# Three projection blocks by Strassen's seven products, and filler work in quarter units

### What is the reference?

```python
proj = h @ w_in                       # [1024 x 1024] @ [1024 x D_IN]
(fq, fk, fv, ff, mqk, mv, mi, mf, mo, hf, hq, hi, hg, gates) = jnp.split(proj, split_idx, axis=-1)
y_fox = forgetting_attention(rms(fq), rms(fk), fv, logsigmoid(ff))       # 8 heads
y_ml  = mlstm(silu(conv(mqk)), mv, mi, mf) * sigmoid(mo)                 # chunks of 128
y_hg  = hgrn2(silu(hq), hf, hi) * silu(hg)                               # 4 heads
merged = sum(sigmoid(gates)[b] * (y_b @ w_branch[b]) for b in branches)
x = x + g1 * (merged @ w_out)
x = x + g2 * moe(norm(x))             # 64 experts, 8 per token
```

### What was edited?

The blocks `mqk`, `hf` and `hq` are moved to the front of the line and computed between the key projection and the attention by seven products of half-size matrices: each block is 2 halves of 7 products of 4 matmuls, 56 in place of 64. GpSimd forms the sums of operands (four of `h`, and four more for each block's weights), ScalarE copies two products out of PSUM, VectorE does five additions in each half. The two units that ran ahead of the attention before belong to those blocks. The other 80 units stay filler, counted now in quarters of 2 matmuls, with new lists.

```diff
-        TBLOCKS = ["fv", "fq", "fk", "mqk", "mv", "mo", "hf", "hq", "hi", "hg"]
+        SBLOCKS = ["mqk", "hf", "hq"]
+        NS = len(SBLOCKS)
+        TBLOCKS = ["fv", "fq", "fk", *SBLOCKS]
...
-        FOX_FIRST, FOX_FILL = 2, ((1, 1), (1, 1, 1))
-        CONV_FILL = [2, 2, 2, 1]
-        ML_FILL, ML_LAST = [1, 2, 1], 3
-        HG_FILL = [8, 1, 1, 1, 1, 1, 1, 1, 0, 1, 1, 3]
-        FOX_HALVES = FOX_FIRST + FSTEPS // 2 * sum(sum(f) for f in FOX_FILL)
+        FOX_FIRST, FOX_FILL = 4, ((2, 1), (2, 1, 1))
+        CONV_FILL = [4, 4, 4, 2]
+        ML_FILL, ML_LAST = [2, 3, 2], 6
+        HG_FILL = [10, 2, 2, 2, 2, 2, 2, 2, 0, 2, 2, 4]
+        FOX_QUARTERS = FOX_FIRST + FSTEPS // 2 * sum(sum(f) for f in FOX_FILL)
...
+            b11, b12, b21, b22 = (hT[:, 4 * k:4 * k + 4, BW * h:BW * (h + 1)] for k, h in product(range(2), range(2)))
+            g.tensor_tensor(tf3, b22, b12, ALU.subtract).then_inc(s_tform, 1)
+            link(g.tensor_tensor(tf1, b12, b11, ALU.subtract))
...
+            def weight_forms(b):
...
+                g.tensor_tensor(wf3, a11, a21, ALU.subtract).then_inc(s_wform, 1)
+                link(g.tensor_tensor(a21, a21, a22, ALU.add))
...
-                for k in range(z * KD // 2, (z + 1) * KD // 2):
+                for k in range(z * KD // 4, (z + 1) * KD // 4):
...
-            for u in range(U_B + 2):
+            for u in range(U_B):
                 project(u)
...
+            def seven_product(x, l, r, first=True):
+                for k in range(4):
+                    mm = t.matmul(bank(x), l[:, k, :], r[:, k, :], start=first and k == 0, stop=(k == 3), skip_group_check=not first)
+                mm.then_inc(s_prod, 1)
...
+                seven_product(x, a11, b11)
+                pe.wait_ge(s_wform, WF0 + 4 * b + 1)
...
+                seven_product(z, cut(wf3), tf3)
...
+                pe.wait_ge(s_copy, CP0 + 2 * g + 1)
+                seven_product(x, a12, b21, first=False)
...
+                seven_product(y, cut(wf2), tf2)
...
+                pe.wait_ge(s_copy, CP0 + 2 * g + 2)
+                seven_product(x, a21, tf1)
+                pe.wait_ge(s_add, AD0 + 5 * g + 2)
+                seven_product(z, a22, tf4, first=False)
+                pe.wait_ge(s_wform, WF0 + 4 * b + 4)
+                pe.wait_ge(s_add, AD0 + 5 * g + 3)
+                seven_product(x, cut(wf4), b22, first=False)
+
+            for b in range(NS):
+                for c in range(2):
+                    seven(b, c)
...
+            for g in range(2 * NS):
+                x, y, z = (0, 1, 2) if g % 2 == 0 else (1, 0, 2)
...
+                link(v.tensor_tensor(u2s, p1s, bank(y), ALU.add))
+                dve.sem_inc(s_add, 1)
+                link(v.tensor_tensor(u3s, u2s, bank(z), ALU.add))
...
+                v.tensor_tensor(stg[1], u3s, bank(x), ALU.add).then_inc(s_add, 1)
...
+                v.tensor_tensor(stg[2], u2s, bank(z), ALU.add).then_inc(s_add, 1)
...
+                v.tensor_tensor(stg[3], u2s, bank(x), ALU.add).then_inc(s_add, 1)
```

More of the change, by code:

```diff
@@ L159, in layer_kernel @@
         hln = [view(8192, T)] + [hE0] * 3
+        tf1, tf4, tf2, tf3 = (view(at, 4, BW) for at in (12288, 14336, 18432, 20480))
+        wf2, wf3, wf4 = (view(at, 4, FF) for at in (16384, 17408, 22528))
+        p1s, u2s, u3s = (view(at, BW) for at in (25088, 24576, 23552))
         gt = [view(12288 + 512 * j, BW) for j in range(3)]
@@ L220, in layer_kernel @@
         past, over, items = view(12000, NV)[0:NE, :], view(12040, 4)[0:NE, :], view(12048, 3, NV)[0:NE]
-        TBLOCKS = ["fv", "fq", "fk", "mqk", "mv", "mo", "hf", "hq", "hi", "hg"]
+        SBLOCKS = ["mqk", "hf", "hq"]
+        NS = len(SBLOCKS)
+        TBLOCKS = ["fv", "fq", "fk", *SBLOCKS]
+        TBLOCKS += [n for n in ("mqk", "mv", "mo", "hf", "hq", "hi", "hg", "g0", "g1", "g2", "g3", "g4", "g5") if n not in SBLOCKS]
         NADA, NLATE = 4, 4 * D // (BW // 2)
@@ L231, in layer_kernel @@
         ADA = (0, 2, 1, 3)
-        TRANSPOSED = {3, 6, 7} | set(range(10, 16))
+        TRANSPOSED = {q for q, n in enumerate(TBLOCKS) if n in ("mqk", "hf", "hq", "g0", "g1", "g2", "g3", "g4", "g5")}
         NU, U_B = 8 * 16, 24
+        U_S = U_B + 8 * NS
         FSTEPS = FH // 2 * NT
-        FOX_FIRST, FOX_FILL = 2, ((1, 1), (1, 1, 1))
-        CONV_FILL = [2, 2, 2, 1]
-        ML_FILL, ML_LAST = [1, 2, 1], 3
-        HG_FILL = [8, 1, 1, 1, 1, 1, 1, 1, 0, 1, 1, 3]
-        FOX_HALVES = FOX_FIRST + FSTEPS // 2 * sum(sum(f) for f in FOX_FILL)
-        assert FOX_HALVES + sum(CONV_FILL) + NT * sum(ML_FILL) + ML_LAST + HH * sum(HG_FILL) == 2 * (NU - U_B - 2)
+        FOX_FIRST, FOX_FILL = 4, ((2, 1), (2, 1, 1))
[3 more added lines that the diff above has]
+        FOX_QUARTERS = FOX_FIRST + FSTEPS // 2 * sum(sum(f) for f in FOX_FILL)
+        assert FOX_QUARTERS + sum(CONV_FILL) + NT * sum(ML_FILL) + ML_LAST + HH * sum(HG_FILL) == 4 * (NU - U_S)
         fox_place = lambda n: (n // NT, NT - 1 - n % NT)
@@ L245, in layer_kernel, with unit_count @@
         fox_step = [n for n in range(FSTEPS) for _ in range(fox_chunks(n))]
-        U_C = U_B + 2 + FOX_HALVES // 2
-        assert FOX_HALVES % 2 == 0
+        U_C = U_S + FOX_QUARTERS // 4
+        assert FOX_QUARTERS % 4 == 0
+        def unit_count(u):
+            return u if u < U_B else u - 8 * NS
         def unit_bank(u):
-            return u % 2 if U_B + 2 <= u < U_C else u % 3
+            return u % 2 if U_S <= u < U_C else u % 3
         def bank_free(u):
-            if U_B + 2 <= u < U_C:
-                return max(u - 1, U_B + 2)
-            return max(u - 2, U_C) if u >= U_C else u - 2
+            n = unit_count(u)
+            if U_S <= u < U_C:
+                return max(n - 1, U_B)
+            return max(n - 2, unit_count(U_C)) if u >= U_C else n - 2
+        seven_rows = lambda b, c: [8 * b + v for v in (2 * c, 5 + 2 * c, 4 + 2 * c, 1 + 2 * c)]
+        stored = [r for b in range(NS) for c in range(2) for r in seven_rows(b, c)] + list(range(8 * NS, NU - U_B))
+        stored_as = {r: o for o, r in enumerate(stored)}
         slot = lambda b: ada3 if b == ("ada", 3) else ring[:, place[b] % 3]
         flat = lambda v: v.rearrange("p a n -> p (a n)")
-        R_MQK, R_MV, R_MO, R_HF, R_HQ, R_HI, R_HG, R_G = (8 * j for j in range(8))
+        row_of = {n: 8 * (q - 3) for q, n in enumerate(TBLOCKS) if q >= 3}
+        R_MQK, R_MV, R_MO, R_HF, R_HQ, R_HI, R_HG = (row_of[n] for n in ("mqk", "mv", "mo", "hf", "hq", "hi", "hg"))
         early = ExitStack()
@@ L324, in layer_kernel @@
                     e_T, e_red, e_idx, e_lists, e_sc, *e_w[2:], *e_v[2:]]
+        s_tform, TF0 = s_rs, 1
+        s_wform, WF0 = s_vt, 1
+        s_prod, PR0 = s_cond, 1
+        s_copy, CP0 = s_rows, 1
+        s_add, AD0 = s_er, 2
         class Chain:
@@ L349, in block_done @@
                 eng.wait_ge(s_adm, j + 1)
+            elif kind == "w" and 3 <= j < 3 + NS:
+                eng.wait_ge(s_prod, PR0 + 14 * (j - 2))
             elif kind == "w":
-                eng.wait_ge(s_pj, 8 * (j + 1))
+                eng.wait_ge(s_pj, unit_count(8 * j + 7) + 1)
             elif kind == "wb":
@@ L357, in rows_stored @@
         def rows_stored(eng, row, n):
-            for r in range(max(row, row + n - 4), row + n):
-                eng.wait_ge(s_st[r % 4], 16 * (r // 4 + 1))
+            last = {}
+            for r in range(row, row + n):
+                o = stored_as[r]
+                last[o % 4] = max(last.get(o % 4, 0), o // 4 + 1)
+            for slot_, count in sorted(last.items()):
+                eng.wait_ge(s_st[slot_], 16 * count)
         def rms_scale(link, ss, width, out_):
@@ L436, in load_block @@
                 elif kind == "w":
-                    c0 = col[TBLOCKS[j]] if j < 10 else col["gates"] + BW * (j - 10)
+                    name = TBLOCKS[j]
+                    c0 = col[name] if name in col else col["gates"] + BW * int(name[1:])
                     src = w_in[:, c0:c0 + BW].rearrange("(k p) n -> p k n", p=P)
@@ L468, in store_rows, with store_seven, load_free @@
             def store_rows(u):
-                sp.wait_ge(s_ev, u + 1)
+                sp.wait_ge(s_ev, unit_count(u) + 1)
                 sp.dma_start(proj_d[u - U_B], stg[u % 4]).then_inc(s_st[(u - U_B) % 4], 16)
[L472 to L477, removed]
+            def store_seven(g):
+                for n, row in enumerate(seven_rows(g // 2, g % 2)):
+                    if n == 0:
+                        sp.wait_ge(s_copy, CP0 + 2 * g + 2)
+                    else:
+                        sp.wait_ge(s_add, AD0 + 5 * g + 2 + n)
+                    sp.dma_start(proj_d[row], stg[n]).then_inc(s_st[n], 16)
+            def load_free(u):
+                n = nxt
+                while n < len(order) and (order[n - 3][0] == "ada" or (order[n - 3][0] == "w" and 8 * order[n - 3][1] + 7 <= u)):
+                    load_block(n)
+                    n += 1
+                return n
+            nxt = load_free(U_B)
```

(148 more changed lines are left out.)

### What did one profiled run look like?

How to read it: one execution, slowest core, us unless ns; L and a number is a source line. 1 busy time by engine, 2 the same in 40 slices (tenths; PEclk the granted TensorE clock), 3 DMA queues, 4 the chain that set the end, 5 groups by cost and what they waited for, 6 DMA issues and landing times.

```text
span 2550.3 us, 32576 instructions
## 1 busy us (share of the span) xinstructions
PE 2447.2 (96%) x8606; PEld 1200.2 (47%) x8607; DVE 1130.3 (44%) x2668; ACT 491.9 (19%) x909; POOL 639.9 (25%) x653
## 2 busy tenths in 40 slices
PE   6999999999989999999999999899999999999995
PEld 3444555555445465565444445344444444344442
DVE  3365444444546555445244666433333333333332
ACT  3311333323311314323111112200000000000000
POOL 0000000000211000000211233654635544644541
PEclk9999999999989999999999999999999999999998
DMA  9122143431724232222334313688979989989993
GB/s 274 47 50 75 64 123 92 123 112 58 190 66 91 79 79 78 86 73 75 122 110 126 110 58 128 212 266 274 312 244 364 341 277 338 361 287 342 375 305 77
DMA packets 122932, 437.50 MB, mean 172 GB/s; under 512 B 22204, under 2 KB 24460, under 8 KB 97120
## 3 DMA queue, kind: packets, MB, share of 16 engines
q1 hardware_dynamic: 78208, 306.91, 34.8%
q0 software_dynamic: 44640, 129.49, 19.0%
HBM read 369.72 MB, written 73.93 MB: 174 GB/s over the span
## 4 chain that ended last, share of the span: by engine, by line
PE 89%; DMA 5%; issue 2%; DVE 2%; ACT 1%; POOL 1%; POOLq 0%; SPq 0%; DVEq 0%; ACTq 0%
PE psum L879 34%; PE psum L1283 16%; PE psum L1333 8%; PE psum L1137 6%; PE psum L1288 4%; PE psum L1154 4%; DMA out_x<-mem,put 2%; PE psum L1094 2%; PE psum L1339 2%; PE psum L973 2%; PE psum L963 2%; PE psum L982 2%; PE psum L1198 1%; PE psum L1221 1%; DMA mem<-in_ada_w 1%
## 5 line engine op out<-in xcount | busy, mean ns | idle before, releaser
L879 PE MATMUL psum<-mem 128*128 128x512 f32 x2048 | 914.0, 597 | 2.0 <-ACT mem L1465 2.0
L879 PEld LDWEIGHTS psum<-mem 128*128 128x128 f32 x2048 | 379.7, 192 | 418.5 <-issue 417.5
L1283 PE MATMUL psum<-mem 128*128 x1008 | 447.8, 600 | 12.3 <-issue 7.3
L728 POOL DMA_INDIRECT mem<-h_d,idx x312 | 316.0, 1013 | 288.9 <-DVE idx L2427 173.5
L1283 PEld LDWEIGHTS psum<-mem 128*128 128x128 f32 x1008 | 192.4, 193 | 263.4 <-issue 262.9
L1333 PE MATMUL psum<-mem 128*128 128x512 f32 x504 | 238.1, 605 | 5.5 <-DVE mem L2382 4.6
L2405 DVE TENSOR_TENSOR mem<-mem,psum 128x256 f32<-128x256 f32 x93 | 39.2, 422 | 391.5 <-ACT mem L1722 387.1
L733 POOL DMA_INDIRECT out_x<-mem,put x93 | 141.9, 1526 | 172.6 <-issue 172.0
L1512 ACT ACTIVATE mem<-psum 128x512 f32<-128x512 f32 x128 | 75.8, 595 | 497.9 <-PE psum L879 495.1
L1137 PE MATMUL psum<-mem 128*128 128x512 f32 x384 | 165.0, 593 | 0.0
L1722 ACT ACTIVATE mem<-psum 128x256 f32<-128x256 f32 x93 | 35.6, 383 | 632.8 <-PE psum L1283 498.3
(11 more groups left out here) (380 smaller groups left out, 2376.0 us busy)
## 6 DMA issues: line engine op xcount, KB each, us to landing
mem<-in_exp_w SPq DMA_DIRECT2D x201, 1024.0 KB, 11.6
mem<-in_w_in SPq DMA_DIRECT2D x16, 2048.0 KB, 14.2
proj_d<-mem SPq DMA_DIRECT2D x104, 256.0 KB, 2.0
mem<-in_ada_w POOLq DMA_DIRECT2D x16, 1024.0 KB, 5.9
mem<-proj_d POOLq DMA_DIRECT2D x56, 256.0 KB, 3.0
mem<-proj_d POOLq DMA_DIRECT2D x20, 512.0 KB, 5.0
mem<-in_ada_w SPq DMA_DIRECT2D x4, 2048.0 KB, 19.6
mem<-in_w_branch SPq DMA_DIRECT2D x3, 2048.0 KB, 8.1
```

What stands on the lines that cost most here:

```text
L728: g.indirect_dma_start(x[:, 2 * P * n:2 * P * (n + 1)], None, h2_q, bass.IndirectOffsetOnAxis(ap=idx[:, p, j, n:n + 1], axis=0), bounds_ch ...
L879: mm = t.matmul(bank(unit_bank(u)), l, r, start=(k == 0), stop=(k == KD - 1))
L1283: return t.matmul(bank(4 + j), xgT[r][:, k, P * j:P * (j + 1)], up_piece(h, r, k), start=(k == 0), stop=(k == KD - 1))
```

### How long did it take before?

| | before |
|---|---|
| median of 3 runs | 2547.67 us |
| profiled execution, its own time | 2551.99 us |
| span of its profile | 2550.3 us |
| TensorE busy | 2447.2 us (96%) |
| VectorE busy | 1130.3 us (44%) |
| ScalarE busy | 491.9 us (19%) |
| GpSimd busy | 639.9 us (25%) |
| mean granted TensorE clock | 0.987 |

### What was expected?

TensorE, busy 96% of the span, was taken to bound the mixer. The terms -21.4 + 5 + 37.5 + 15 gave +36 us, taken as +31 us: 2579 us, range 2553 to 2597.

### What happened to the run time?

New time over old: 1.022, so slower.

| | before | after |
|---|---|---|
| median | 2548.93 us (8 runs) | 2604.3 us (8 runs, 2602.45 to 2610.77) |
| ratio after / before | | 1.022, 95% interval 1.0209 to 1.0231 |
| profiled execution, its own time / span | 2551.99 / 2550.3 us | 2606.81 / 2604.8 us |
| mean granted TensorE clock | 0.987 | 0.976 |

What follows compares the result with a forecast made beforehand.

Steps and rivals of the forecast that it cites:

- the size of the waits at the heads: HGRN head changes: shorter filler becomes TensorE waiting, 12 us at three changes and 1.5 us after the last head, 37.5 us.
- the assumption that GpSimd's operand sums hide behind TensorE's products: Seven-product blocks: GpSimd's sums and VectorE's additions hide behind products of 3.6 us each; 3 us allowed, attention included.
- The products removed: Projection: 24 of 1024 matmuls go, at 0.893 us each, so TensorE loses 21.4 us of work.
- A chain between two heads: HGRN head changes: GpSimd's load to VectorE's operands stays as long with nil slack; 13.4 us less filler becomes almost all waiting.
- Each wait brings the clock down: After each head-change wait TensorE runs at 0.50 for ten microseconds, about 5 us each, 15 us over three heads.
- The attention and the mLSTM have room: Attention steps have spare time on VectorE; 3 us allowed there with the sums, and 2 us in the mLSTM.
- The sum: Whole kernel: -21.4 + 5 + 37.5 + 15 = +36 us, taken as +31 us, giving 2579 us.
- the 5 us taken off: Whole kernel: +36 us lowered to +31 us, as the clock may hold through part of the waits.
- the clock term: HGRN heads: slow TensorE clock after the three head-change waits, 15 us.
- The strongest way to the other side: HGRN head changes: loads and ScalarE keep step with shorter filler, no wait arises, 2528 us; chance of faster 0.13.

Runs made afterwards that it cites:

- the run with both edits: The kernel after with filler put back at the HGRN heads, taken from the attention, and GpSimd's sums spread between normalisations: 2530.69 us, ratio 0.9934 to the kernel before.

### Why was the prediction right in direction and too small?

The main cause of the slowdown is the filler taken out of the HGRN heads (the projection products that are dealt out between their steps to keep TensorE busy), not the seven products. Four heads lost 55.0 us of projection work (eight units of eight matmuls), and their stretch grew from 360.4 to 367.6 us, a loss of 62.2 us. Cutting the same filler in the kernel before, with no seven-product block at all, made it 61.7 us slower (2609.96 us); putting it back in the kernel after, at the expense of the attention, made that 63 us faster (2541.51 us).

Two steps of the forecast failed. The larger failure is the size of the waits at the heads, 37.5 us, which took the chain of work between two heads to be as long as before; the chain grew at all three head changes, and the waits were 53.1 us. The other is the assumption that GpSimd's operand sums hide behind TensorE's products; they held up VectorE, and TensorE waited 12.2 us for it.

- *The products removed are worth 21.4 us.* Right. The long run of them gives 0.859 us for one, so 24 are 20.6 us, and with filler and GpSimd's sums both mended the kernel came to 2530.69 us, 17.6 us under the one before.
- *A chain between two heads does not shorten with the filler, so the filler removed there becomes waiting.* Right, and the main term. GpSimd loads the next head's gates only when the last head is finished, then ScalarE and VectorE prepare its operands; TensorE, which had reached this point with no slack, now got there early three times.
- *Some 12 us at three head changes, 36 us, and 1.5 us after the last head.* Too small, and the larger of the two failures. The waits were 17.6, 13.9 and 14.8 us, 46.3 us in all, and 1.7 us at each of the four heads' ends, 6.8 us: 53.1 us in place of 37.5. The step took the chain's length from the trace before, 29.1 us, as fixed. The chain grew from 29.1, 28.8 and 28.3 us at the three changes to 35.6, 31.5 and 32.8 us, 13.6 us together; with the old lengths the waits would have been about 39.5 us (an estimate, 53.1 less 13.6), close to the forecast. The growth is in the loads of the head's gates, which now met a 2 MB weight block each time and landed in 11.7, 8.4 and 9.1 us, in place of 5.6, 5.6 and 5.1. Moving filler also moves the moment at which the ring of weight buffers asks for its next block. That the block slows the loads is read from the traces; no run changed it alone.
- *Each wait brings the clock down, 5 us at each of three heads.* Right in kind, too large. The granted clock fell to 0.50, the lower level, in each of the three long waits, and the first products after them ran at it. But the stretch lost 62.2 us, of which 53.1 are waits, so some 9 us are left for the clock and all else, not 15.
- *The operand sums on GpSimd should hide behind the products; 3 us are allowed for them and the attention.* Wrong, and the other failure. The sums were weighed against TensorE's products, under which they would fit, and not against what VectorE does at that moment, the normalisation of queries and keys. VectorE's instructions of 0.17 us took 4.4 us while GpSimd's sums ran, one normalisation lasted 28 us, and TensorE waited 12.2 us for it. With the sums spread between the normalisations that wait was gone and the first attention product started 11.4 us earlier, though that run's median, 2598.16 us, is by itself not clear of the kernel after; with the filler mended as well, spreading them took another 10.8 us off the median, clear of noise.
- *The attention and the mLSTM have room, 2 us allowed for the second.* Right. The attention waited 1.5 us, and with 55 us less of filler again still 1.5 us. The unused room there is the other side of the main cause: the cut was made where nothing could be spared, and could have been made where it cost nothing.
- *The sum.* The forecast added 37.5, 15 and 5 us of losses to a saving of 21.4, took 5 us off the result, and gave 2579 us, with 2597 us as the upper end. The measured 2604.3 us lies 25 us above. The head waits were 15.6 us too small; the other stretches lost some 13 us, most of it VectorE's standstill, where 5 were allowed; the 5 us taken off came back, and the products saved 0.8 us less. Against this the clock term was some 6 us too large. The last 2 us lie between medians and profiled executions.
- *The strongest way to the other side, that loads and ScalarE's work keep step with the shorter filler,* did not come about: the loads start when the head before is finished, and that came about 9 us after the head's last products in both kernels. (Its time, 2547.67 less 21.4 us, is 2526 us and not 2528.)

### What carries over to other kernels?

Where an engine that runs in order is kept busy with filler, the filler has a price by its place: between two steps it covers one fixed chain, and its length should be compared with that chain's, step by step, before any of it is moved. That length is not a constant either: here moved filler brought a weight block beside the chain's loads, and three chains grew by 13.6 us. When work is saved, the filler is best taken out where the consumer's operands were ready long before; here the attention gave up 55 us for nothing and the HGRN heads gave up 55 us for 62. Elementwise work handed to an idle GpSimd is not free when VectorE is in a chain of small dependent instructions at that time: each one can be held for a whole GpSimd instruction.

### What did the runs show of the hardware?

- One sum of two 128 x 2048 float32 operands took 4.51 us on GpSimd, and VectorE's two-input instruction of 128 x 8, begun while it ran, took 4.40 us in place of 0.17.
- Not only two-input instructions were held. In the run with both edits, where GpSimd's sums start at the end of a normalisation, VectorE's one-input scaling of 128 x 8 was held as well. Its timeline:

```profile
229.16 3.64 DVE L396 TENSOR_SCALAR newton<-stat 128x8 f32<-128x8 f32 x1
237.62 3.64 DVE L396 TENSOR_SCALAR newton<-stat 128x8 f32<-128x8 f32 x1
```

  The Trainium skill's page "SBUF — State Buffer", section "Who interferes with whom", lists `tensor_scalar` among the instructions that can enter a two-port mode and then contend; this row agrees, with 3.64 us beside the 0.17 us that the same instruction takes alone.
- The two loads of 512 KB that GpSimd issues at a head change landed in 5.1 to 5.6 us at the three changes of the kernel before, with no load of 2 MB issued in the 10 us ahead of them. Where SyncE's queue had issued one less than 5 us ahead, they took 11.7, 8.4 and 9.1 us (the kernel after) and 11.5, 9.0 and 8.7 us (the kernel before with the heads' filler cut).
